# A head's input projections among the chunk steps of the period ahead of it, and merge groups in the first half of a period

## The edit

The steps MX and RX of a head move from the start of its period into gaps 5 to 8 of the period ahead of it, between the chunk steps; those of the first head move ahead of the first period. The merge groups move out of gaps 5 to 8 into gaps 0 to 4, and one stays in gap 9. WO, WM and WY of the last head's period stand one gap earlier. RS moves from the start of the next period to the end of its own, RB and the E steps stand between the two CV steps and behind them, and ET stands behind the MZ and RC steps.

```diff
--- before.py
+++ after.py
@@ -102,11 +102,14 @@
 
 def gap_steps(t, h, NT):
 
     gaps = [[] for _ in range(10)]
+    if h == 3 and t < NT - 1:
+        gaps[0] += [("GA", t + 1, 0, 0)]
     if t > 0:
         merge = [(k, t - 1, d, 0) for d in range(KC) for k in ("GM", "GR", "BM", "BR")]
-        counts = ((1, 0, 1, 1, 1, 2, 1, 1, 1, 1), (1, 1, 1, 1, 1, 1, 1, 1, 1, 1),
-                  (1, 1, 1, 1, 1, 1, 1, 1, 1, 0), (0, 1, 1, 1, 0, 0, 0, 0, 0, 0))
+        counts = ((2, 1, 2, 2, 2, 0, 0, 0, 0, 1), (2, 2, 1, 2, 2, 0, 0, 0, 0, 1),
+                  (2, 1, 1, 2, 2, 0, 0, 0, 0, 1), (0, 1, 1, 1, 0, 0, 0, 0, 0, 0))
         done = sum(sum(c) for c in counts[:h])
         for gap, n in zip(gaps, counts[h]):
             for _ in range(n):
@@ -123,57 +126,49 @@
         gaps[7] += [("X3", n, 0, b)]
     if h == 3 and t < NT - 1:
         n = t + 1
-        gaps[0] += [("GA", n, 0, 0)]
         gaps[2] += [("GB", n, 0, 0)]
         gaps[3] += [("GB", n, 1, 0)]
         gaps[4] += [("GB", n, 2, 0)]
         gaps[6] += [("GC", n, 0, 0)]
         gaps[8] += [("GD", n, 0, 0)]
         gaps[9] += [("GE", n, 0, 0)]
+    if h < 3 or t < NT - 1:
+        n, i = (t, h + 1) if h < 3 else (t + 1, 0)
+        gaps[5] += [("MX", n, i, 0)]
+        gaps[6] += [("MX", n, i, 1)]
+        gaps[7] += [("RX", n, i, 0)]
+        gaps[8] += [("RX", n, i, 1)]
     if h == 3 and t > 0:
         p = t - 1
         for s in range(NSUB):
-            gaps[5 + s] += [("WO", p, s, 0), ("WO", p, s, 1), ("WM", p, s, 0)]
-            gaps[6 + s] += [("WY", p, s, 0)]
+            gaps[4 + s] += [("WO", p, s, 0), ("WO", p, s, 1), ("WM", p, s, 0)]
+            gaps[5 + s] += [("WY", p, s, 0)]
     return gaps
 
 
 def period(t, h, prev, gaps):
 
     if prev:
-        yield ("RS", *prev, 0)
         yield ("E0", *prev, 0)
-    if not prev:
-        yield ("GA", t, 0, 0)
-    yield ("MX", t, h, 0)
+    yield ("CV", t, h, 0)
+    if prev:
+        yield ("RB", *prev, 0)
+    yield ("CV", t, h, 1)
     if prev:
         yield ("E1", *prev, 0)
-    yield ("MX", t, h, 1)
-    if prev:
         yield ("EH", *prev, 0)
-    if not prev:
-        yield ("GB", t, 0, 0)
-    yield ("RX", t, h, 0)
-    if not prev:
-        yield ("GB", t, 1, 0)
-    yield ("RX", t, h, 1)
-    if not prev:
-        yield ("GB", t, 2, 0)
-    if prev:
-        yield ("RB", *prev, 0)
         yield ("RB", *prev, 1)
-    yield ("CV", t, h, 0)
-    yield ("CV", t, h, 1)
     if t == 0:
         yield ("QW", t, h, 0)
-    if prev:
-        yield ("ET", *prev, 0)
     if not prev:
         yield ("GC", t, 0, 0)
     yield ("MZ", t, h, 0)
     yield ("RC", t, h, 0)
     yield ("MZ", t, h, 1)
     yield ("RC", t, h, 1)
+    if prev:
+        yield ("ET", *prev, 0)
     yield ("SC", t, h, 0)
     yield from gaps[0]
     if not prev:
@@ -211,6 +206,7 @@
         if s < 3:
             yield ("RE", t, h, s - 1)
         yield from gaps[5 + s]
+    yield ("RS", t, h, 0)
     yield ("L2", t, h, 3)
     yield from gaps[9]
 
@@ -225,18 +221,25 @@
         yield ("X3", 0, 0, s)
     yield ("DM", -1, 3, 0)
     yield ("DR", -1, 3, 0)
+    yield ("GA", 0, 0, 0)
+    yield ("MX", 0, 0, 0)
+    yield ("MX", 0, 0, 1)
+    yield ("GB", 0, 0, 0)
+    yield ("RX", 0, 0, 0)
+    yield ("GB", 0, 1, 0)
+    yield ("RX", 0, 0, 1)
+    yield ("GB", 0, 2, 0)
     prev = None
     for t in range(NT):
         for h in range(H):
             yield from period(t, h, prev, gap_steps(t, h, NT))
             prev = (t, h)
     p = NT - 1
-    yield ("RS", *prev, 0)
     yield ("E0", *prev, 0)
     yield ("GM", p, 0, 0)
+    yield ("RB", *prev, 0)
     yield ("E1", *prev, 0)
     yield ("EH", *prev, 0)
-    yield ("RB", *prev, 0)
     yield ("RB", *prev, 1)
     yield ("RZ", *prev, 0)
     yield ("RY", *prev, 0)
```

## The program it belongs to

```
xn = rms_norm(x, g_pre);  proj = xn @ w_in      # r_x r_z m_x m_z m_o m_i m_f gate_r gate_m
u = causal_dwconv(r_x)
h_r = rg_lru(u, headwise(u, rg_w_a), headwise(u, rg_w_x), rg_lambda)   # linear recurrence over the sequence
y_r = h_r * silu(r_z)
c = silu(causal_dwconv(m_x))
q, k = heads(headwise(c, ..));  v = heads(headwise(m_x, ..))
# mLSTM in chunks of 128 tokens, per head, with a carried state (C, n, m)
h_m = mlstm_chunkwise(q, k, v, i_pre, logf)
h_m = headnorm(sigmoid(m_o) * h_m) + ml_skip * c
y_m = h_m * silu(m_z)
y = sigmoid(gate_r) * (y_r @ w_branch_r) + sigmoid(gate_m) * (y_m @ w_branch_m)
out = x + rms_norm(y @ w_out, g_post)
```

## The kernel as it stood

| what | before |
|---|---|
| time, median of 3 runs | 1680.27 us (1679.67 to 1680.54) |
| the profiled execution: its own time, its span | 1680.74 us, 1679.1 us |
| spans of the 8 cores | 1648.3 to 1679.1 us |
| TensorE (PE) busy | 1535.6 us, 91% of the span |
| VectorE (DVE) busy | 1008.9 us, 60% |
| ScalarE (ACT) busy | 1042.2 us, 62% |
| GpSimd (POOL) busy | 490.5 us, 29% |
| copy of an MX result by VectorE | 64 times, median 0.693 us |

### Its profile

How to read it: one execution, slowest core, us unless ns; L and a number is a source line. 1 busy time by engine, 2 the same in 40 slices (tenths; PEclk the granted TensorE clock), 3 DMA queues, 4 the chain that set the end, 5 groups by cost and what they waited for, 6 DMA issues and landing times.

```text
span 1679.1 us, 27693 instructions; the slowest of 8 cores (1648.3 to 1679.1 us)
## 1 busy us (share of the span) xinstructions
PE 1535.6 (91%) x8800; PEld 809.7 (48%) x8800; DVE 1008.9 (60%) x2260; ACT 1042.2 (62%) x1725; POOL 490.5 (29%) x1162
## 2 busy tenths in 40 slices
PE   4788899898999999999999989999899999999795
PEld 2444455444555445555455445554455554545342
DVE  3456566566576656675566656666567665666532
ACT  4667657574677756676566746767566765666411
POOL 6333324333222251124222232222512233220303
PEclk9789799999999999999999989999999999999898
DMA  8975457787544384444644455443734446333653
GB/s 163 217 166 146 92 136 174 187 190 230 181 136 138 93 259 122 132 143 134 219 131 127 121 181 175 133 143 90 257 119 140 126 138 214 111 116 113 209 180 126
DMA packets 128695, 260.53 MB, mean 155 GB/s; under 512 B 14376, under 2 KB 14760, under 8 KB 128552
## 3 DMA queue, kind: packets, MB, share of 16 engines
q1 hardware_dynamic: 115928, 235.69, 44.9%
q0 software_dynamic: 12624, 23.07, 9.4%
HBM read 244.02 MB, written 37.75 MB: 168 GB/s over the span
## 4 chain that ended last, share of the span: by engine, by line
PE 52%; DVE 18%; DMA 11%; issue 7%; ACT 6%; POOL 4%; SPq 1%; DVEq 0%; POOLq 0%; ACTq 0%
PE ps L575 51%; DMA wbf<-s_ring 5%; DVE s_ti L77 4%; DMA s_xt<-x 2%; DVE s_a2s L66 2%; DMA out<-s_xt 2%; POOL s_xt L66 2%; DVE s_scm L74 2%; DMA s_wx<-wgate 2%; DVE s_Cst L74 1%; DVE s_obuf L74 1%; DVE s_ymT L66 1%; ACT L63 1%; POOL s_rs L66 1%; DVE s_to_ L74 1%
## 5 line engine op out<-in xcount | busy, mean ns | idle before, releaser
L575 PE MATMUL ps<-s_xnT,s_ring 128*128 128x512 bf16 x3072 | 710.3, 382 | 10.2 <-DVE s_obuf L74 5.2
L575 PEld LDWEIGHTS ps<-s_xnT,s_ring 128*128 128x128 bf16 x3072 | 300.2, 99 | 359.0 <-issue 30.0
L63 ACT ACT_TABLE_LOAD x107 | 137.3, 1283 | 50.5 <-PE ps L575 48.0
L74 DVE SCALAR_TENSOR_TENSOR s_ti<-ps,s_ti 128x512 f32<-128x512 f32 x64 | 44.1, 689 | 170.4 <-ACT s_tz L63 170.4
L66 POOL TENSOR_TENSOR s_rs<-s_epsv,s_neghalf 128x4 f32<-128x4 f32 x32 | 32.6, 1020 | 381.5 <-DVE s_epsv L74 381.4
L63 ACT ACTIVATE s_hn<-s_to_,s_nmr,s_rs 128x256 bf16<-128x256 f32 x128 | 66.3, 588 | 120.9 <-DVE s_nmr L74 120.9
L63 ACT ACTIVATE s_trm<-ps 128x512 f32<-128x512 f32 x128 | 77.0, 601 | 100.7 <-PE ps L575 100.6
L575 PE MATMUL ps<-s_ring,s_yT 128*128 128x512 bf16 x512 | 122.9, 395 | 11.9 <-DMA s_ring<-wbf 10.0
L575 PE MATMUL ps<-s_ring,s_xnT 128*128 128x256 bf16 x1024 | 126.5, 278 | 0.0
L575 PE MATMUL ps<-s_ymT,s_ring 128*128 128x512 bf16 x512 | 120.9, 379 | 4.9 <-DVE s_scm L74 2.1
L71 POOL TENSOR_SCALAR s_scm<-s_c,s_pv 128x512 f32<-128x512 f32 x64 | 44.3, 692 | 273.9 <-DVE s_ymT L66 273.9
(11 more groups left out here) (156 smaller groups left out, 2648.0 us busy)
## 6 DMA issues: line engine op xcount, KB each, us to landing
s_ring<-wbf SPq DMA_DIRECT2D x624, 256.0 KB, 3.0
s_xt<-x SPq DMA_DIRECT2D x63, 512.0 KB, 4.8
s_ring<-wbig POOLq DMA_DIRECT2D x80, 256.0 KB, 7.3
wbf<-s_ring SPq DMA_DIRECT2D x80, 256.0 KB, 5.2
out<-s_xt SPq DMA_DIRECT2D x32, 512.0 KB, 5.9
s_yT<-wqkv POOLq DMA_DIRECT2D x2, 512.0 KB, 12.8
s_obuf<-x SPq DMA_DIRECT2D x1, 512.0 KB, 10.4
s_wv<-wqkv POOLq DMA_DIRECT2D x1, 512.0 KB, 22.5
```

The lines of the kernel that those rows point to most:

```text
L63: return self.on(self.eng.activation(out, in_, func, **kw))
L74: return self.on(self.eng.scalar_tensor_tensor(out, a, s, b, op0, op1))
L575: return q.on(eng.matmul(out, lhsT, rhs, start=start, stop=stop))
```

## A guess before measuring

TensorE was taken to set the time, with only its idle time able to move. Gains of 17, 3 and 5 us less 7 us added gave 18 us off 1680: 1662 us, 8 times in 10 between 1646 and 1682.

## Timing with the edit

The kernel now needs 5.3% more time.

The changed kernel takes 1769.8 us (1766.5 to 1771.6, 4 runs) where the kernel before takes 1680.4 us: a ratio of 1.0527, with a 95% interval from 1.0506 to 1.0549. It is slower by 5.3%; the forecast was 1.1% faster. In some executions the cores of one die had a lower granted clock and the time was 3% or more longer; the times here are medians of the other executions. The profiled execution took 1768.1 us, and its span on the slowest core is 1766.5 us, on all eight cores 1747.8 to 1766.5 us.

A forecast was written before the change was run, and what follows sets the result against it.

The forecast's parts named there:

- the wait of CV for the MX copy: At the head of a period, CV's 19.2 us of waits for VectorE's copy would nearly all go: 17 us gained.
- The shorter wait for the output rows: WY's results block a bank for 5.2 us; with the five banks turning more slowly, 3 us would be gained.
- The waits for the denominators in the chunk steps: L0's 15.7 us of waits: 5 us gained in the first tile, 7 us added by VectorE copies in chunk steps.
- the 0.78 us wait: In a chunk step before the change, L0 still waited 0.78 us behind a one-projection filler read as 1.73 us.
- what is added: In some 24 chunk steps, fillers ending in a 0.69 us VectorE copy add 0.3 us each, 7 us.
- TensorE's work is the same: TensorE, busy 1535.6 of 1679.1 us, has the same work before and after, so only its idle time can move.
- The other side of the forecast: Two chunk steps in each of 32 periods wait 0.78 us, 50 us in all: about 1694 us; slower had chance 0.15.

## Review

### Why the prediction was wrong

**The main cause.** One buffer set, reused by the next head, lay across the step that the change moved. ET, the transposition that lets VectorE multiply the finished head with its gate silu(MZ), went from ahead of the MZ and RC steps to behind them. ScalarE may write the next head's gate only after that multiplication, and TensorE needs the PSUM bank that this write empties. TensorE therefore idles about 2.4 us in each of 31 periods, 74.8 us in all, a wait that the trace of before does not have. Moving ET alone in the kernel before gave the same wait (74.7 us) and 1764.5 us. Giving the gate a second set of buffers in the changed kernel took the wait to 3.4 us and the time from 1769.8 to 1673.5 us, while the same second set gave the old order only 0.4%. This is shown both ways.

**What was foreseen.** That the wait of CV for the MX copy would go (17 us expected) held: 19.2 us are gone, and it is gone on all eight cores, where it was 13.2 us in the mean. The shorter wait for the output rows, 3 us expected and 3.1 measured, is luck: it compares the slowest core before with another one after, and in the mean of the eight cores this wait went from 1.7 to 2.2 us. The waits for the denominators in the chunk steps were sized wrongly in both terms: the forecast had 5 us gained in the first tile and 7 us lost elsewhere to the new copies on VectorE; in fact 14.0 us went (8.6 us of waits before lay in the first 220 us) and nothing was added. Why they went outside the first tile too, no run shows. (The forecast read the filler ahead of the 0.78 us wait as 1.73 us; its row has 1.89. No term hangs on it.)

**The step that failed.** The forecast put what is added at 7 us, all of it in the chunk steps, the place to which projections move. The move of ET behind MZ and RC, which stands in the diff, it put at nothing and gave no reason; it measured 74.8 us of idle time. Nor did it price the place that MX and RX leave. They had been 6.9 us of TensorE's work behind which the E steps of the head before could end. With them gone, ET had to wait for its input or be moved, and the diff moved it. The forecast did not ask, for ET, which buffers it sets free: `q.wait_ge(v_ym, n - 1)` in the silu of MZ states it, and the trace of before shows it as 62.5 us of waits of ScalarE that did not reach TensorE, because MZ, RC, MZ, RC stood behind ET. With ET put back in front of those four the changed kernel took 1858.1 us, with 142.0 us of waits for ET's input: with one set of buffers neither of the two places works in the new order.

**The second failing.** The forecast said that TensorE's work is the same, so that only its idle time can move. The work was the same, 8800 matmuls, and its busy time still grew by 28.9 us. Behind some of the new gaps the granted clock is lower. The columns of the following view of the changed kernel are the stretch in us, its length, the busy time and count of PE, PEld, DVE, ACT and POOL, then the granted clock, the DMA share and GB/s:

```profile
843.20:846.20 3.00, 2.99 (x8) 1.08 (x9) 0.69 (x1) 2.67 (x5) 2.24 (x10) 0.50 0.34 135
846.20:849.10 2.90, 2.90 (x10) 1.10 (x9) 0.00 (x0) 0.60 (x1) 2.90 (x13) 0.64 0.51 129
849.10:855.00 5.90, 5.90 (x29) 2.67 (x28) 1.38 (x2) 2.28 (x4) 2.29 (x7) 1.00 0.79 254
```

At 843.2 us TensorE comes out of a gap of 2.44 us, with four shorter ones of 1.05 us in all just ahead of it, and works at half the clock, 1.2 GHz; from 849.1 us at the latest it has the whole, 2.4 GHz. The 16 matmuls there took 6.10 us where 16 others take 3.62. At 897.0 us, after a gap of 2.44 us alone, the granted clock was 1.00. But the short gaps are not needed for it. The first merge projection of the second head, in two tiles of the changed kernel:

```profile
266.28 1.89 PE L578 MATMUL ps<-s_ymT,s_ring 128*128 128x512 bf16 x8 [2.44 <-ACT s_szm L63]
476.57 3.38 PE L578 MATMUL ps<-s_ymT,s_ring 128*128 128x512 bf16 x8 [2.44 <-ACT s_szm L63]
```

Both come after the same steps, with no other idle time of TensorE in the 11 us ahead of the gap, and yet the granted clock was 1.00 behind the first and 0.55 behind the second. In the seven tiles with this step the eight matmuls took 1.89 us four times and 3.36 to 3.40 us three times; what separates them the traces do not show. Of the 25 new gaps that the timeline of this core shows with eight or sixteen matmuls of 512 columns right behind them, 16 were followed by slow ones, which took about 26 us longer together than the same matmuls behind the other nine. That is most of the 28.9 us. The mean granted clock of the eight cores is 0.952 to 0.960 in the changed kernel, 0.964 to 0.974 before, and 0.972 to 0.979 in the changed kernel with two sets of the gate buffer.

**The other side of the forecast** was slower by waits for the denominators, 1694 us. The time did end on that side, but not by that way: these waits fell to 1.7 us.

**With the main cause out of the way the gain is still not there.** With two buffer sets the new order takes 1673.5 us, the old order 1674.2 us. In the traces of these two kernels, each on its slowest core, the new order lacks 14.1 us of waits for the MX copy, 13.9 for the denominators, 9.0 for `s_scm` and 5.7 for the state, 42.7 us together. It has 9.4 us more for weights from the ring, 10.7 for ET's input, 13.8 for `s_yrT` and 9.9 for `s_wqk`, 43.8 us together. In the mean of the eight cores it is 42.2 against 39.9 us. That these cancel is read from the two traces, and none of the four new waits was tried by itself. That for `s_yrT` stands, in the timeline, at the first BR projection of a tile, which now comes right behind RY: seven tiles, 2 us each. Nearly all of those for weights stand at the output projections, and those for `s_wqk` in the first tile.

The page "Perfetto Trace Analysis" of the Trainium skill, section "Optimization Strategy", says that the same gap repeating on the engine that should be saturated can mean that there is not enough SBUF or PSUM for the next tile, and names the buffer count. The trace agrees: 31 gaps of about 2.4 us, and a second set of one buffer, in the same number of bytes, closed all but 3.4 us of them.

### What to carry to other kernels

Before a step is moved past others, list the buffers and banks that it sets free, and find who of the steps that it passes writes them. A wait of an engine off the bottleneck (62.5 us of ScalarE here) is harmless only as long as enough work of the bottleneck engine stands behind the step that ends it, so it belongs in the sum as soon as that order changes. Work that is moved to fill a hole also leaves one: price the place that it leaves as well as the one to which it goes.

### What the runs showed of the hardware

A gap of TensorE cost more than its length in places: with the same 8800 matmuls its busy time was 1529.1 us with a span of 1668.6 us, and 1564.5 us with a span of 1766.5 us, 35.4 us more beside 62.5 us more of idle time. The half clock came after some gaps of 2.44 us and not after others, also at the same step of the program: of 25 gaps 16 were followed by slow matmuls, 1.3 to 2.8 us longer each time, and nine were not.
